# Expert passes: bias products of the next item moved in front of the down product, two banks exchanged

## The diff under test

The bias products become a function of their own, `bias(i)`. Item i+1's are issued in `down(i)`, behind the turns and in front of the down product; those of item 0 stand in front of the loop. The gate tile is turned first and into U0, the rows second and into G. ScalarE copies the gate tile before it makes the columns. The bias products into U0 wait for that copy.

```diff
-            def turn_rows(i, bank=bankU0):
+            def turn_rows(i, bank):
...
-            def up(i, e, halfway=None):
+            def bias(i):
+
                 pe.wait_ge(q["hot_ready"], i + 1)
-                pe.wait_ge(q["u_free"], i + 1)
-                pe.sem_inc(item_begun, 1)
                 for b, bank in ((1, bankU1), (0, bankU0)):
-                    if b == 0 and not halfway:
-                        pe.wait_ge(q["x_rows"], i + 1)
+                    if b == 0:
+                        pe.wait_ge(q["pg_rows"], i + 1)
                     for g in range(GROUPS):
                         r = slice(E * b, E * b + E)
-                        ins = mm(bank[CAP * g:CAP * g + CAP, 0:WIDE], hot[r, :], bup[r, WIDE * g:WIDE * g + WIDE], start=True, stop=False)
+                        ins = mm(bank[CAP * g:CAP * g + CAP, 0:WIDE], hot[r, :], bup[r, WIDE * g:WIDE * g + WIDE], start=True, stop=True)
                 ins.then_inc(q["bias_used"], 1)
-                if halfway:
-                    pe.wait_ge(q["x_rows"], i + 1)
+
+            def up(i, e, halfway=None):
+                pe.sem_inc(item_begun, 1)
+                pe.wait_ge(q["x_rows"], i + 1)
                 for k in range(CHUNKS):
...
-                            ins = mm(bank[CAP * g:CAP * g + CAP, 0:WIDE], xe[:, k, :], ring[:, k, a:a + WIDE], start=False, stop=(k == CHUNKS - 1))
+                            ins = mm(bank[CAP * g:CAP * g + CAP, 0:WIDE], xe[:, k, :], ring[:, k, a:a + WIDE], start=False, stop=(k == CHUNKS - 1),
+                                     skip_group_check=True)
...
             def down(i, e):
...
                 ins.then_inc(q["act_turned"], 1)
+                pe.wait_ge(q["pg_ready"], i + 1)
                 pe.wait_ge(q["u_free"], i + 2)
-                turn_rows(i + 1)
-                pe.wait_ge(q["pg_ready"], i + 1)
                 for t in range(TT):
-                    ins = tp(bankG[:, P * t:P * t + P], pg[:, t, :], ident)
+                    ins = tp(bankU0[:, P * t:P * t + P], pg[:, t, :], ident)
                 ins.then_inc(q["pg_turned"], 1)
+                turn_rows(i + 1, bankG)
+                bias(i + 1)
                 pe.wait_ge(q["act_t"], i + 1)
...
+            pe.wait_ge(q["u_free"], 1)
+            bias(0)
             up(0, 0, turn_gates)
...
                 up(i, e)
-                pe.wait_ge(q["pg_rows"], i + 1)
                 gather(i + 1)
...
             def columns_in(i):
                 act.wait_ge(q["x_turned"], i + 1)
-                expert_columns(act, bankU0).then_inc(q["x_rows"], 1)
+                expert_columns(act, bankG).then_inc(q["x_rows"], 1)
...
                 rows_in(i + 1)
-                columns_in(i + 1)
                 act.wait_ge(q["pg_turned"], i + 2)
                 act.wait_ge(q["scattered"], i + 1)
-                act.activation(pgt, bankG[:, 0:S], ACT.Copy).then_inc(q["pg_rows"], 1)
+                act.activation(pgt, bankU0[:, 0:S], ACT.Copy).then_inc(q["pg_rows"], 1)
+                columns_in(i + 1)
```

## The computation

```python
N_EXPERTS, TOP_K, D_MODEL, SEQ = 32, 4, 1024, 256
def expert_block(args):            # the rows of one expert, and its number
    xb, eb = args
    up = jnp.dot(xb, w_up[eb]) + b_up[eb]          # 1024 -> 2048
    glu, lin = jnp.split(up, 2, axis=-1)
    glu = jnp.minimum(glu, SWIGLU_LIMIT)
    lin = jnp.clip(lin, -SWIGLU_LIMIT, SWIGLU_LIMIT)
    act = glu * jax.nn.sigmoid(SWIGLU_ALPHA * glu) * (lin + 1.0)
    return jnp.dot(act, w_down[eb]) + b_down[eb]   # 1024 -> 1024
...
out = jnp.zeros((N + 1, D_), h.dtype).at[row_tok].add(yb * row_gate[:, None])
```

## The kernel as it stood

| what | value |
|---|---|
| median of 3 runs | 1900.63 us (1899.93 to 1900.73) |
| profiled execution: its own time, its span | 1903.35 us, 1901.6 us |
| TensorE matmul busy | 1836.0 us (97%) |
| GpSimd busy | 1009.6 us (53%) |
| VectorE, ScalarE busy | 790.5 us (42%), 430.7 us (23%) |
| DMA moved | 555.29 MB, 292 GB/s over the span |
| chain that ended last, by engine | PE 58%, DMA 21%, DVE 9%, POOL 4%, issue 4% |
| granted TensorE clock | 0.991 of full speed |

### One profiled run, no edit

How to read it: one execution, slowest core, us unless ns; L and a number is a source line. 1 busy time by engine, 2 the same in 40 slices (tenths; PEclk the granted TensorE clock), 3 DMA queues, 4 the chain that set the end, 5 groups by cost and what they waited for, 6 DMA issues and landing times.

```text
span 1901.6 us, 29435 instructions
## 1 busy us (share of the span) xinstructions
PE 1836.0 (97%) x11090; PEld 1158.4 (61%) x11091; DVE 790.5 (42%) x1386; ACT 430.7 (23%) x1032; POOL 1009.6 (53%) x518
## 2 busy tenths in 40 slices
PE   7999999999999999999999999999999999999999
PEld 4886733333333333333333334877999998789998
DVE  2756423232232232223222223577456646663441
ACT  2135322221222122212122213252111013411100
POOL 0000077777767777777767774005576520237755
PEclk9999999999999999999999999999999999999999
DMA  9973899999999999999999999241354583125543
GB/s 351 314 264 123 334 414 428 424 427 427 425 428 386 428 425 426 426 425 428 425 395 427 425 427 371 84 155 45 113 176 114 150 279 120 50 79 163 172 119 88
DMA packets 195464, 555.29 MB, mean 292 GB/s; under 512 B 13435, under 2 KB 152078, under 8 KB 161470
## 3 DMA queue, kind: packets, MB, share of 16 engines
q1 hardware_dynamic: 190560, 551.02, 75.2%
q10 hardware_dynamic: 4270, 1.98, 0.4%
q0 software_dynamic: 560, 1.25, 0.2%
HBM read 553.16 MB, written 2.64 MB: 292 GB/s over the span
## 4 chain that ended last, share of the span: by engine, by line
PE 58%; DMA 21%; DVE 9%; issue 4%; POOL 4%; ACT 2%; SPq 1%; POOLq 0%; ACTq 0%; DVEq 0%
DMA ring_and_columns<-in_w_up_dram 20%; PE bank L2226 19%; PE bank L1637 11%; PE bank L1658 6%; POOL ring_and_columns L1573 4%; PE bank L2001 3%; PE bank L1996 3%; PE bank L1212 2%; PE bank L1611 2%; PE bank L1490 2%; PE bank L2015 2%; PE bank L1594 2%; PE bank L1218 1%; DMA w_gate_rows<-in_w_in_dram 1%; DVE ring_and_columns L2793 1%
## 5 line engine op out<-in xcount | busy, mean ns | idle before, releaser
L1573 POOL COPY ring_and_columns<-ring_and_columns 128x2048 f32<-128x2048 f32 x248 | 462.5, 1894 | 236.9 <-PE bank L1637 104.1
L1637 PE MATMUL bank<-ring_and_columns,cst 128*64 128x512 f32 x2176 | 478.4, 595 | 9.8 <-POOL ring_and_columns L1573 8.3
L1637 PEld LDWEIGHTS bank<-ring_and_columns,cst 128*64 128x64 f32 x2176 | 151.2, 137 | 333.8 <-issue 286.5
L2226 PE MATMUL bank<-ring_and_columns 128*128 128x136 f32 (+1 forms) x2592 | 303.4, 280 | 10.5 <-DVE probs L2837 7.8
L2226 PEld LDWEIGHTS bank<-ring_and_columns 128*128 128x128 f32 x2592 | 301.2, 193 | 11.5 <-DVE probs L2837 8.1
L1573 POOL COPY ring_and_columns<-anteroom_last 128x2048 f32<-128x2048 f32 x124 | 231.3, 1894 | 68.0 <-DMA anteroom_last<-in_w_up_dram 30.6
L1658 PE MATMUL bank<-ring_and_columns,pass_work 128*64 128x512 f32 x1088 | 241.0, 595 | 5.5 <-DVE pass_work L1760 5.5
L2358 POOL TENSOR_TENSOR ring_and_columns<-ring_and_columns 128x1024 f32<-128x1024 f32 (+1 forms) x28 | 72.7, 2596 | 305.2 <-ACT out_stats L2368 115.4
L1658 PEld LDWEIGHTS bank<-ring_and_columns,pass_work 128*64 128x64 f32 x1088 | 77.6, 137 | 147.0 <-issue 142.5
L1751 DVE TENSOR_SCALAR pass_work<-bank 128x512 f32<-128x512 f32 x34 | 23.5, 691 | 335.9 <-PE bank L1637 335.9
L1736 DVE COPY hot<-cst 64x64 f32 x34 | 32.6, 959 | 231.4 <-PE bank L1626 231.4
(11 more groups left out here) (542 smaller groups left out, 2210.5 us busy)
## 6 DMA issues: line engine op xcount, KB each, us to landing
ring_and_columns<-in_w_up_dram SPq DMA_DIRECT2D x97, 2048.0 KB, 10.6
ring_and_columns<-in_w_down_dram SPq DMA_DIRECT2D x33, 2048.0 KB, 10.6
anteroom_last<-in_w_up_dram SPq DMA_DIRECT2D x31, 2048.0 KB, 10.5
anteroom_last<-in_w_down_dram SPq DMA_DIRECT2D x31, 2048.0 KB, 10.7
ring_and_columns<-in_w_gu_dram SPq DMA_DIRECT2D x44, 1024.0 KB, 6.1
ring_and_columns<-in_w_in_dram SPq DMA_DIRECT2D x33, 1024.0 KB, 12.0
ring_and_columns<-in_w_down_dram SPq DMA_DIRECT2D x32, 704.0 KB, 7.0
ring_and_columns<-in_w_ada_dram SPq DMA_DIRECT2D x8, 2048.0 KB, 13.6
```

The lines of the kernel that those rows point to most:

```text
L1573: pool.tensor_copy(ring[:, k, :], anteroom(j % ANTE)[:, SLOT * half:SLOT * half + SLOT]).then_inc(ante_copied, 1)
L1637: ins = mm(bank[CAP * g:CAP * g + CAP, 0:WIDE], xe[:, k, :], ring[:, k, a:a + WIDE], start=False, stop=(k == CHUNKS - 1))
L2226: ins = mm(pb[bank][:, h * m:h * m + h], w[:, k, P * m:P * m + P], moving[:, k, :], start=(first and m == 0 and k == 0), stop=(last and m ...
```

## A guess before measuring

Weight transfers were taken to bound a long stretch, then TensorE alone from 970.86 to 1170.01 us. Terms of -1.4, +0.85 and +0.2 us summed to about -0.4 us: 1900.2 us, 8 in 10 between 1897.2 and 1902.2.

## On the chip

The edit hardly moved the run time (+0.27%).

| | before | after |
|---|---|---|
| median, 20 runs each | 1900.74 us | 1906.01 us |
| lowest to highest | 1898.07 to 1906.62 us | 1899.96 to 1912.35 us |
| ratio after / before, 95% interval | | 1.0027 [1.0018, 1.0036] |
| profiled execution: its own time, its span | 1903.35 us, 1901.6 us | 1903.07 us, 1901.3 us |
| TensorE matmul busy | 1836.0 us (97%) | 1833.8 us (96%) |

What follows compares the result with a forecast made beforehand.

Steps and rivals of the forecast that it cites:

- An item: Expert stage, each item: bias products delay down by about 0.85 us, return 1.0 us before up; net about 0.2 us saved.
- The strongest way to the other side: Expert items: late gate tile copy splits bias products into two rounds, item about 0.5 us longer, about 1905 us; slower: 0.08.
- The last stretch of the stage: After 970.86 us, TensorE alone: seven full items give -1.4 us, the last down product +0.85 us.
- The late slabs at the start: Start of the experts: down slabs come free later, pushing first transfers by up to 0.9 us; +0.2 us taken.
- the sum: Whole kernel: seven items, last down product and start together give about -0.4 us, 1900.2 us, no measurable change.

## Afterwards

### Why the prediction was wrong

Main cause: the expert stage became 1.3 us longer, and with a stage of that length TensorE's clock falls to 1.2 GHz for some 10 us of the second block's attention, which costs about 4.3 us more; 1906.0 us came out where 1900.2 us was forecast, within 1897.2 to 1902.2. With the second block of the old kernel merely started 1.6 us later, and the experts as they were, the kernel took 1905.7 us with the mean granted clock at 0.9906 (0.9925 in the old kernel); started 3.3 us later it took 1903.5 us, about the delay alone, with the clock at 0.9923. In eight traces of these kernels the way from the last scatter of the experts to one fixed place in that attention took 119.5 us in the five without the fall and 123.7 to 123.8 us in the three with it.

- An item (up to 64 tokens of one expert) was forecast to shrink by about 0.2 us, with 1.0 us of bias products taken from one place and put into another. Right: 27.17 us became 26.91.
- The strongest way to the other side was a late copy of the gate tile, which splits the bias products and makes an item 0.5 us longer, with about 1905 us. It didn't come: the copy ended at 802.12 us, the bias products began at 802.03 and took 1.22 instead of 1.09 us. That its 1905 us lies near the measured 1906.0 is chance.
- The last stretch of the stage, where TensorE alone sets the end, was forecast at -1.4 us for seven items and +0.85 for the last. It went from 206.93 to 206.07 us, -0.86; right in sign and within 0.3 us.
- The late slabs at the start (1 MB pieces of the weights that down frees later, so that their places are refilled later) were taken at +0.2 us out of up to 0.9: this term was mis-sized. The copy into the down product's first slab waited 5.45 us instead of 4.15, and the stretch up to the first wait for weights grew by 1.05 us (0.61 in a second pair of traces).
- The same loss at the expert with a second item was left out of the sum, though TensorE falls behind there too and the slabs of down come free later there too. It was +1.15 us (1.42 in the second pair). With the bias products put behind the down product, and all else of the change kept, this stretch went from 418.08 back to 416.87 us (416.93 before), and the kernel took 1901.0 us, ratio 1.0000 to the old one. So it is the place of the bias products in front of the down product, not the exchange of banks, that costs; a sum with both terms as measured would have said about 1902, still within the range.
- The step that failed most: the sum took what follows the experts as fixed, so that a shift of the stage's end would pass through one to one. It doesn't. The granted clock of the runs was 0.9900 in the mean after and 0.9925 before, and a stretch of half clock between 1275 and 1285 us is in both traces of the kernel after and in neither of the two of the old one. The page "TensorE: Matmul & The Clock Gate" of the Trainium skill (section "What's actually happening") says that the clock gate is driven by how busy the engine has been recently, and that what it looks at is free-running and does not start anew with a kernel. The first half fits: the clock falls behind a stretch in which TensorE is kept waiting, 8.69 us busy of 10, though with the bias products behind down the same 8.69 us went without a fall. By the second half one would expect that a shift of 1.6 us averages out over executions; the measurement says that it doesn't here, and it decides.

What stays open: why executions of one kernel meet the clock's changes in so nearly the same way at that place. In the eight traces the fall goes with the length of the expert stage (945.3 to 945.7 us with it; 943.9 to 944.2 and 947.2 to 947.4 us without; 945.58 us without it in the one trace whose stage holds 1.52 us of half clock), and not with the time from the start of the execution. So the first block, where every trace has half clock somewhere between 75 and 150 us, may bring the later work into step; that was not tried, and with one execution to a trace it is no more than a pattern.

### What to carry to other kernels

Work that fills a hole is only free up to the size of the hole: what sticks out delays the consumer behind it, and if that consumer frees buffers for a stream that is the limit elsewhere, the loss is taken where the stream starts anew, and here it was not given back up to the stream's next restart. Put filler behind the product that frees the buffers. And a gain or loss of a microsecond ahead of a stage in which TensorE waits in short pieces can change that stage's clock: time many executions, look at the granted clock of each, and shift the stage by a known delay before a difference of a quarter of a per cent is put down to the change itself.

### What the runs showed of the hardware

A delay of 1.6 us in front of the second block cost 4.6 us by the ratio of the times, with the mean granted clock at 0.9906, and one of 3.3 us cost 3.4 us, with the clock at 0.9923. At half clock a group of eight products of 272 columns took 4.00 us instead of 2.10, and the stretch at 1.2 GHz came without any wait of TensorE longer than 1.31 us in the 10 us ahead of it. With down and up as neighbours of one tile shape, up began 6.92 us after down; before, with the bias products behind down, these began 7.02 us after it.
